# Hybrid decoder layer on 8 cores: in each attention step the weighted sum is issued ahead of the scores

## The diff under test

In each slot TensorE now issues the weighted sum of tick u-2 first and the score matmul of tick u behind it. The instructions, their waits and the other engines' programs are the same.

```diff
--- before.py
+++ after.py
@@ -962,16 +962,6 @@
                                      start=True, stop=True).then_inc(s_mm, 1)
                         elif slot[0] == "T":
                             u = slot[1]
-                            if u < len(TICKS[c]):
-                                h, p, kt = TICKS[c][u]
-                                j0, w = pieces_of(c)[p]
-                                t = TB[c] + u
-                                if p == 0 and kt == 0:
-                                    e.wait_ge(s_ev, GI[("K", c, h)] + 1)
-                                if t >= 2:
-                                    e.wait_ge(s_ex, t - 1)
-                                e.matmul(out=pS[t % 2][:, 0:128 * w], lhsT=KT[c % 2][:, h, kt * 128:(kt + 1) * 128],
-                                         rhs=qT[:, h, j0 * 128:(j0 + w) * 128], start=True, stop=True).then_inc(s_S, 1)
                             if 0 <= u - 2 < len(TICKS[c]):
                                 h, p, kt = TICKS[c][u - 2]
                                 j0, w = pieces_of(c)[p]
@@ -987,6 +977,16 @@
                                                     rhs=V[c % 2][:, kt, h, :], start=(kt == 0 and c0 == 0), stop=(kt == 3),
                                                     skip_group_check=True)
                                 inst.then_inc(s_pv, 1)
+                            if u < len(TICKS[c]):
+                                h, p, kt = TICKS[c][u]
+                                j0, w = pieces_of(c)[p]
+                                t = TB[c] + u
+                                if p == 0 and kt == 0:
+                                    e.wait_ge(s_ev, GI[("K", c, h)] + 1)
+                                if t >= 2:
+                                    e.wait_ge(s_ex, t - 1)
+                                e.matmul(out=pS[t % 2][:, 0:128 * w], lhsT=KT[c % 2][:, h, kt * 128:(kt + 1) * 128],
+                                         rhs=qT[:, h, j0 * 128:(j0 + w) * 128], start=True, stop=True).then_inc(s_S, 1)
                         elif slot[0] == "W":
                             _, j, ncg, part = slot
                             gi = GI[("W", j, ncg)]
```

## The computation

```python
def fox_attention(q, k, v, logf):
    cT = jnp.cumsum(logf, axis=1).transpose(0, 2, 1)
    ...
    def block(args):
        i, qi, ci = args
        s = jnp.einsum('bqhd,bkhd->bhqk', qi, k).astype(jnp.float32) * scale
        bias = ci[..., :, None] - cT[..., None, :]
        ...
        s = jnp.where(mask, s + bias, -jnp.inf)
        p = jax.nn.softmax(s, axis=-1).astype(v.dtype)
        return jnp.einsum('bhqk,bkhd->bqhd', p, v)
```

## The kernel as it stood

| what | value |
|---|---|
| median time of 3 runs | 1784.27 us (1780.07 to 1978.37) |
| the profiled execution's own time | 1779.47 us |
| its span, slowest core | 1777.9 us (cores 1759.5 to 1777.9) |
| TensorE matmul busy | 1622.7 us, 91% of the span |
| ScalarE busy | 909.6 us, 51% |
| VectorE busy | 755.6 us, 43% |
| score matmuls, line 973 | x768, 250.3 us busy |
| weighted-sum matmuls, line 986 | x2304, 256.8 us busy |
| TensorE busy in 100 us, at 600, 800, 900, 1100, 1300 us | 98.41, 97.83, 96.92, 97.92, 98.99 us |
| ScalarE busy in the same five stretches | 72.93, 74.36, 71.44, 71.29, 55.04 us |
| granted clock in the same five stretches | 1.00 in each |

### Its profile

The page is one execution under the profiler, slowest core; times in us unless marked ns, Lnnn a source line. Parts: engine busy times, 40 slices in busy tenths (PEclk is TensorE's granted clock), DMA queues, the critical chain, the costliest instruction groups (busy, mean ns, idle before and its releaser), DMA issues.

```text
span 1777.9 us, 32898 instructions; the slowest of 8 cores (1759.5 to 1777.9 us)
## 1 busy us (share of the span) xinstructions
PE 1622.7 (91%) x10992; PEld 976.4 (55%) x10992; DVE 755.6 (43%) x1809; ACT 909.6 (51%) x1832; POOL 97.2 (5%) x125
## 2 busy tenths in 40 slices
PE   1798799976499999999999999999999999999998
PEld 1454587433356565665656565665655656555443
DVE  3416993944124333433433343333334334334443
ACT  3520123434227777777777686765655645442332
POOL 0012300001300000000000000000000000001000
PEclk9999699998699999999999999999999999999999
DMA  9666946534823223231415052341523523726532
GB/s 249 190 114 143 203 84 131 131 71 124 231 45 104 57 88 71 79 84 61 108 43 124 21 149 42 103 106 44 143 53 97 132 51 110 139 52 153 166 140 105
DMA packets 51855, 192.96 MB, mean 109 GB/s; under 512 B 8048, under 2 KB 12784, under 8 KB 44144
## 3 DMA queue, kind: packets, MB, share of 16 engines
q0 software_dynamic: 13792, 65.54, 21.4%
q1 hardware_dynamic: 33456, 121.12, 20.9%
q10 hardware_dynamic: 4448, 4.19, 0.7%
HBM read 243.79 MB, written 12.58 MB: 144 GB/s over the span
## 4 chain that ended last, share of the span: by engine, by line
PE 83%; DMA 7%; DVE 3%; issue 3%; ACT 2%; POOL 1%; DVEq 0%; SPq 0%; ACTq 0%; POOLq 0%
PE pm L952 24%; PE pm L939 24%; PE pmm L591 8%; PE pO L986 7%; PE pS L973 7%; PE pm L1004 6%; PE pmm L585 5%; DMA wb<-w_pack 2%; DMA xp<-x_all 2%; DMA xb<-x_own 2%; DMA xp<-w_in 1%; PE pmm L594 1%; DMA gscr<-gfs 1%; DVE acc L703 1%; ACT hb L606 1%
## 5 line engine op out<-in xcount | busy, mean ns | idle before, releaser
L939 PE MATMUL pm<-wv,xT 128*128 128x384 bf16 (+1 forms) x3072 | 515.7, 310 | 33.4 <-DVE V L1104 33.4
L952 PE MATMUL pm<-xT,wk 128*128 128x512 bf16 x2048 | 506.1, 380 | 6.4 <-DVE zs L1114 6.1
L1068 ACT ACTIVATE P<-pS,bdg,rstd 128x128 bf16<-128x128 f32 x512 | 235.2, 459 | 317.4 <-PE pS L973 208.9
L939 PEld LDWEIGHTS pm<-wv,xT 128*128 128x128 bf16 x3072 | 286.5, 98 | 149.6 <-issue 35.3
L952 PEld LDWEIGHTS pm<-xT,wk 128*128 128x128 bf16 x2048 | 184.3, 98 | 158.7 <-issue 9.9
L986 PE MATMUL pO<-V,P 128*128 128x129 bf16 x2304 | 256.8, 221 | 12.9 <-DVE P L1171 12.6
L1071 ACT ACTIVATE P<-pS,bnd,rstd 128x384 bf16<-128x384 f32 (+2 forms) x448 | 265.7, 593 | 0.0
L986 PEld LDWEIGHTS pO<-V,P 128*128 128x128 bf16 x2304 | 188.5, 98 | 135.2 <-issue 24.1
L973 PE MATMUL pS<-qT,KT 128*128 128x384 bf16 (+3 forms) x768 | 250.3, 326 | 6.1 <-ACT P L1071 5.9
L1074 ACT ACTIVATE P<-pS,bnd,rstd 128x384 bf16<-128x384 f32 (+2 forms) x256 | 170.5, 676 | 88.7 <-PE pS L973 73.3
L1110 DVE CAST KT<-pm 128x512 bf16<-128x512 f32 x128 | 88.5, 692 | 266.3 <-PE pm L952 266.3
(11 more groups left out here) (131 smaller groups left out, 926.2 us busy)
## 6 DMA issues: line engine op xcount, KB each, us to landing
xp<-x_all SPq DMA_DIRECT2D x128, 512.0 KB, 4.7
xT<-x_t POOLq DMA_DIRECT2D x32, 1024.0 KB, 15.9
wb<-w_pack POOLq DMA_DIRECT2D x44, 512.0 KB, 8.4
xp<-w_in SPq DMA_DIRECT2D x32, 512.0 KB, 6.6
xb<-x_own SPq DMA_DIRECT2D x8, 1024.0 KB, 14.9
xo<-x_own SPq DMA_DIRECT2D x8, 1024.0 KB, 6.3
out<-obuf SPq DMA_DIRECT2D x16, 512.0 KB, 2.6
wv<-w_out POOLq DMA_DIRECT2D x8, 512.0 KB, 19.4
```

The costliest lines, as they stand in the source:

```text
L939: inst = e.matmul(out=pm[gi % 2][:, 0:w], lhsT=x_[:, k, i * 128:(i + 1) * 128], rhs=wv[:, k, c0:c0 + w], start=(k == 0), stop=(k == 15))
L952: inst = e.matmul(out=pm[gi % 2][:], lhsT=wk[:, k, h * 128:(h + 1) * 128], rhs=x_[:, k, :], start=(k == 0), stop=(k == 15))
L1068: inst = e.activation(out=P[t % 4][:, 0:128], in_=pS[t % 2][:, 0:128], func=AF.Exp, bias=bdg[c % 2][:, kt, h:h + 1], scale=r_)
```

## Expected

The prediction took TensorE, 97 to 99% busy with matmuls from 600 to 1500 us, as the bound. The swap added about 0 and waits 0 to 7 us to 1784, about 1786; it named 1785 us, range 1776 to 1800 us.

## On the chip

Change in run time: +1.0%.

| | before | after |
|---|---|---|
| median | 1782.17 us | 1793.18 us |
| lowest | 1778.22 us | 1790.95 us |
| profiled execution's own time | 1779.47 us | 1794.33 us |
| span of it, slowest core | 1777.9 us (core 7) | 1792.8 us (core 2) |
| span of core 7 | 1777.9 us | 1787.5 us |

The ratio is 1.0104, with a 95% interval of 1.0068 to 1.0140: the change makes the kernel about 1% slower. Ratios and the medians given with the experiments leave out executions in which one die ran at a lower clock; without the one such execution of before, its median is 1780.07 us, and the change costs 13.1 us.

What follows compares the result with a forecast made beforehand.

Steps and rivals of the forecast that it cites:

- the swap itself is free: TensorE, 768 steps: same matmuls in either order, weight loads hidden in both places, so the sum changes by about 0.
- only the waits would pay: TensorE: scores start up to 0.23 us later; steps that then wait lose time, 2 to 7 us in all.
- the later exponential: ScalarE: the exponential waiting for the scores moves up to 0.23 us, 620.54 to about 620.77, shrinking later steps' slack.
- the mask wait that now also holds up the scores: TensorE: a wait for the mask multiply also delays the scores behind it, which before ran ahead of it.
- 10 to 30 steps lose up to 0.23 us, 2 to 7 us: TensorE attention steps with less slack: 10 to 30 lose up to 0.23 us more each, 2 to 7 us.
- 11 mask waits and 2 waits for an exponential: TensorE's waits before the change: 9.7 us in 11 places for the mask multiply, 5.9 us in 2 for an exponential.
- The slack: Tightest place shown, squaring in between: exponential ends 623.52, needing step starts 623.94; 0.42 us shrinks to about 0.2.
- 0 to 7 us: Whole kernel: the sum of changes added to 1784 us, giving about 1786 us.
- The strongest opposing case: First eight chunks: some 220 of 512 steps lose about 0.21 us, 46 us, 1830 us; over 2% slower: 0.06.

## Looking back

### Why the prediction was half right and its size was wrong

The prediction was 1785 us, practically no change, with a range up to 1800 us. The kernel went from 1782.17 to 1793.18 us, ratio 1.0104 with an interval of 1.0068 to 1.0140: inside the range, but a loss where almost none was forecast.

The main cause of the loss is that the wait for VectorE's mask multiply now stands ahead of the score matmul, which used to run during it. With the scores still issued first, but the waits of the weighted sum put ahead of them, each once, the kernel took 1786.09 us against 1778.48; the key parts of the projection in the first eight chunks' attention grew from 331.2 to 335.5 us, where the change made them 336.4. With the mask multiply left out, the two orders differ by 0.5 us in these parts. The second cause is that the scores start 0.23 us later, so that exponentials with a 1.05 us squaring ahead of them miss their step. The value parts grew by 4.3 us (323.5 to 327.9); with the squarings cut to a quarter in the changed order they took 322.6 us, less than before the change. The third works at the same places: what now waits for such an exponential is the weighted sum, which has a second wait behind it, for a mask multiply long done. It started 0.25 us after the exponential's end, where a waiting score matmul had started 0.14 us after it. With the mask multiply and the wait for it left out, the swap cost 2.2 us in the value parts instead of 4.3.

Point by point:

- That the swap itself is free was right. A full step took 0.44 us before (620.01 to 620.45) and 0.45 us after (624.16 to 624.61), and the usual distances between matmuls, 57 and 216 ns, are the same in both orders. The Trainium skill, "TensorE: Matmul & The Clock Gate", section "Step-by-step: what each phase is for", says that only weight loads are pulled ahead and that matmuls stay in program order. The trace agrees: the score matmul at 576.32 us stayed behind a sum that had been idle for 1.37 us, though its own operands had long been there.
- That only the waits would pay was right, and both mechanisms were in the prediction: the later exponential, and the mask wait that now also holds up the scores.
- The step that failed is the term "10 to 30 steps lose up to 0.23 us, 2 to 7 us". Measured on one core, starts late by over 40 ns went from 34 to 77 in the first eight chunks, and from 15.9 to 25.8 us, so 9.9 us; the stage as a whole grew by 11.3 us. Both factors were too small: 43 more places (six of them by a lower clock, see below), not 10 to 30, and the early ones in the key parts lost up to 0.25 us, some in the value parts 0.3. The count was taken from 11 mask waits and 2 waits for an exponential in the list of TensorE's waits. That list shows only what goes past a matmul's recorded end, 0.22 to 0.38 us, while the next matmul may start after 0.06 to 0.22 us. And in the order of before the score matmul hid any mask wait of up to 0.22 us completely. Such waits could not be read as idle time; they had to be looked for as a mask multiply or an exponential that ends just ahead of its weighted sum.
- The slack was read from one place, 0.42 us from the recorded end of an exponential to the start of the step that needs it, and called the tightest one shown. That reading took all of the distance for slack. But a sum of a masked step that waits for an exponential starts 0.25 us after its end, so only 0.17 us were free, less than the 0.23 us by which the scores moved: the same place began 0.05 us late after the change (exponential ended at 623.91 us, sum at 624.16). In the value part of the first chunk the distance was only 0.22 us: the exponential ended at 554.80 us (554.12 + 0.68) and the step that needed it began at 555.02. That place became a wait of 0.25 us.
- The direction of the sum, "0 to 7 us" on 1784, was right, but the time named for it, 1785 us, lay in its lower part. The strongest opposing case, 220 late steps and 1830 us, was far too high: in most steps ScalarE has room for 0.23 us.

What stays open: the mechanisms are not strictly additive, so the shares (about 5 us for the mask wait in the key parts, about 2 each for the late exponentials and for the second wait, of 9.5 us) are good to about 1 us. The second wait was never taken out alone: the mask multiply itself went with it. A further 1.5 us of the stage's 11.3, mean of the cores, is the granted clock: it fell to half for 3.4 us, once on seven of the eight cores, each time right behind a long mask wait (1.7 to 2.1 us from start to start, 1.5 to 1.85 before the change, when it fell on no core in this part of the stage). The prediction had no such term. But waits as long did not always bring it: with the sum's waits moved ahead of the scores, each once, it fell on no core, and in the changed order with short squarings on one. So it isn't shown that the change brings these 1.5 us in every execution.

### What to carry to other kernels

In an engine that works in order, put ahead of a wait whatever does not need it: the independent matmul fills the wait for nothing, and behind it it pays in full, here up to 0.25 us at each of 18 waits of a core. And a wait that is met behind one that is not still costs, here 0.11 us each time. When two independent blocks of one step are swapped, the count of places that matters is not that of the waits shown, but that of the places where a wait was hidden by the block that moves away, and the distance from one start to the next shows them, where the idle time doesn't. Look also at what the producer of the awaited data has to do between (here a squaring of 1.05 us, and a chain of small VectorE operations of 2 us), since that is where the slack ends.

### What the runs showed of the hardware

- A view of waits can miss most of a loss: TensorE's listed waits for the attention rose by 1.9 us (15.6 to 17.5 us from 600 to 1650 us), while the starts of its matmuls in the first eight chunks show 9.9 us. The weight loads' own row moved plainly, from 32 to 109 hold-ups, 24.1 to 59.0 us.
- Waits that are long met are not free behind a stall. With the sum's waits both ahead of the scores and ahead of the sum, the sum mostly started 70 to 180 ns late after a stall, and the kernel took 1791.46 us; with each wait only once these gaps were gone, and it took 1786.09 us. In the changed kernel itself, a sum with one such wait behind the wait for the exponential started 0.25 us after the exponential's recorded end (32 of 32 on core 7, first eight chunks), and one without it 0.14 us after (6 of 6; 16 of 16 of the masked ones too, once the mask multiply and the wait for it were left out).
- 512 multiplies of 128x128 on VectorE, 0.22 us each, cost this kernel more than TensorE's idle time that is put down to them: without them and the wait for them, in the old order, the stage took 1174.5 us instead of 1191.8, 17.3 us less, where the list gave 12.6 us of idle time.
- Right behind a wait of 1.7 us from one matmul's start to the next, core 7 was granted half the clock (1.2 instead of 2.4 GHz) for 3.4 us: matmuls of 512 columns started 427 ns apart instead of 216, and that key part took 42.8 us, against 41.2 on core 1, which kept the clock. Equally long waits in other places and runs passed without it.
